# The entry of the second layer in pairs of blocks, seven half products in place of eight

## The edit

Two blocks now make a pair. The pair's 256 x 1024 rows and the 1024 x 936 weights are each cut into 2 x 2 parts, and the 256 x 936 result comes from seven products of parts (four matmuls of 468 columns each) in place of eight, by the scheme of Strassen and Winograd. VectorE forms four sums of weight parts once (T1 to T4), four sums of row parts for each pair (S1 to S4) and seven sums out of PSUM for each pair (U2, U3, U4 and the four results); ScalarE copies the first product out of PSUM. The scaling of the first expert's row goes from VectorE to ScalarE, and the gain is two operations over 512 columns in place of eight over 128. The rows' work runs one step further ahead of the projection (block s+3 in step s), the transposes of a block two steps ahead and those of its heads two steps behind. GpSimd, ScalarE and VectorE have a new order within a step. The sums of weights lie where slices of the next stage's weights and rows were loaded ahead, so two of the four slices and the second group of rows are loaded after the last product. The diff is cut to the orders of the engines and the new functions; left out are SyncE's stores, which follow the new steps (the last three loads behind them), names of semaphores and buffers (the transposed rows have four buffers for two, the outgoing heads two for four), and the heads' buffer numbers.

```diff
+    HW = NW // 2
...
+    PAIRS = NB // 2
+    SUMS = ("U2", "U3", "C11", "C22", "U4", "C12", "C21")
...
+        w_sums = [arena(g, at, 4, HW) for at in (KD * 512, KD * 512 + 4 * HW, 2 * KD * 512 + 2 * KD * P)]
...
+        B = dict(B11=w[:, lo, left], B21=w[:, hi, left], B22=w[:, hi, right], T3=w[:, lo, right], T1=w_sums[0], T2=w_sums[1], T4=w_sums[2])
+
+        def A(j):
+            even, odd = xT[:, 2 * j % 4, :, :], xT[:, (2 * j + 1) % 4, :, :]
+            s = {f"S{n + 1}": x_sums[:, n, :, :] for n in range(4)}
+            return dict(A11=even[:, lo, :], A12=even[:, hi, :], A21=odd[:, lo, :], A22=odd[:, hi, :], **s)
+
+        TERMS = dict(P1=("A11", "B11"), P2=("A12", "B21"), P3=("S4", "B22"), P4=("A22", "T4"), P5=("S1", "T1"), P6=("S2", "T2"), P7=("S3", "T3"))
+        HELD = dict(P1=0, P6=1, P7=2, P2=3, P5=0, P4=1, P3=2)
+        order = lambda j: ("P1", "P6", "P7", "P2", "P5", "P3", "P4") if j else ("P1", "P2", "P6", "P7", "P5", "P3", "P4")
+        products = lambda j, p: 7 * j + order(j).index(p) + 1
+        sums = lambda j, s: 7 * j + SUMS.index(s) + 1
...
             @block.gpsimd
             def _(pool):
@@ -1828,14 +1852,14 @@
                 for i in range(RING):
                     gather(i)
                 for s in STEPS:
-                    if inside(s + 1):
-                        pool.wait_ge(msx, s + 2)
-                        nc.gpsimd.tensor_tensor(small(s + 1, RSX), small(s + 1, MSX), half[:], ALU.pow).then_inc(rsx, 1)
-                    if inside(s + 2):
-                        pool.wait_ge(msy, s + 3)
-                        nc.gpsimd.tensor_tensor(small(s + 2, RSY), small(s + 2, MSY), half[:], ALU.pow).then_inc(rsy, 1)
-                    if RING <= s + 5 < NB:
-                        gather(s + 5)
+                    if inside(s + 3):
+                        i = s + 3
+                        pool.wait_ge(msy, i + 1)
+                        nc.gpsimd.tensor_tensor(small(i, RSY), small(i, MSY), half[:], ALU.pow).then_inc(rsy, 1)
+                        if RING <= i + 3 < NB:
+                            gather(i + 3)
+                        pool.wait_ge(msx, i + 1)
+                        nc.gpsimd.tensor_tensor(small(i, RSX), small(i, MSX), half[:], ALU.pow).then_inc(rsx, 1)
 
             @block.tensor
             def _(pe):
@@ -1847,16 +1871,40 @@
                         mm = nc.tensor.transpose(px[:, k // 4, (k % 4) * P:(k % 4 + 1) * P], xn[:, i % 2, k * P:(k + 1) * P], g.square[:, C_ID, :])
                     mm.then_inc(xT_done, 1)
 
-                def project(i, n):
-                    c0, c1 = HALF[n]
-                    if i == 0 and n == 0:
-                        pe.wait_ge(g.entry_loaded, 128)
-                    pe.wait_ge(xT_ready, i + 1)
-                    if i >= 2:
-                        pe.wait_ge(nat_ready, i - 1)
-                    for k in range(KD):
-                        mm = nc.tensor.matmul(pp[i % 2][:, n, 0:c1 - c0], xT[:, i % 2, k, :], w[:, k, c0:c1], start=(k == 0), stop=(k == KD - 1))
-                    mm.then_inc(proj_done, 1)
+                def multiply(j, p):
+                    if p == "P1":
+                        pe.wait_ge(xT_ready, 2 * j + 1)
+                        if j == 0:
+                            pe.wait_ge(g.entry_loaded, 128)
+                        else:
+                            pe.wait_ge(summed, sums(j - 1, "U4"))
+                    elif p == "P6":
+                        pe.wait_ge(x_sums_ready, 3 * j + 1)
+                        if j == 0:
+                            pe.wait_ge(w_sums_ready, 1)
+                        else:
+                            pe.wait_ge(summed, sums(j - 1, "C21"))
+                    elif p == "P7":
+                        pe.wait_ge(x_sums_ready, 3 * j + 2)
+                        if j == 0:
+                            pe.wait_ge(w_sums_ready, 2)
+                        else:
+                            pe.wait_ge(summed, sums(j - 1, "C12"))
+                    elif p == "P2" and j:
+                        pe.wait_ge(summed, sums(j - 1, "C11"))
+                    elif p == "P5":
+                        pe.wait_ge(copied, j + 1)
+                    elif p == "P3":
+                        pe.wait_ge(x_sums_ready, 3 * j + 3)
+                        pe.wait_ge(summed, sums(j, "U3"))
+                    elif p == "P4":
+                        pe.wait_ge(summed, sums(j, "U2"))
+                        if j == 0:
+                            pe.wait_ge(w_sums_ready, 3)
+                    a, b, to = A(j)[TERMS[p][0]], B[TERMS[p][1]], pp[HELD[p]]
+                    for k in range(4):
+                        mm = nc.tensor.matmul(to[:, 0:HW], a[:, k, :], b[:, k, :], start=(k == 0), stop=(k == 3))
+                    mm.then_inc(product, 1)
...
 
-                keep_clock(nc, g, pq[:, 0, :], 20)
+                keep_clock(nc, g, pq[:, 0, :], 22)
                 for s in STEPS:
-                    if s == 0:
-                        keep_clock(nc, g, pq[:, 0, :], 2)
-                    if inside(s):
-                        project(s, 0)
-                    if inside(s + 1):
-                        turn(s + 1)
-                    if inside(s):
-                        project(s, 1)
-                    if inside(s - 1):
-                        turn_heads(s - 1)
+                    j = s // 2
+                    todo = [] if not inside(s) else order(j)[4:] if s % 2 else order(j)[:4]
+                    for n, p in enumerate(todo):
+                        multiply(j, p)
+                        if n == 0 and inside(s + 2):
+                            turn(s + 2)
+                        if n == (1 if s % 2 else 2) and inside(s - 2):
+                            turn_heads(s - 2)
+                    if not todo:
+                        if inside(s + 2):
+                            turn(s + 2)
+                        if inside(s - 2):
+                            turn_heads(s - 2)
...
-                def natural(i):
+                def scaled(i):
                     u = i % RING
-                    act.wait_ge(proj_done, 2 * i + 2)
-                    if i >= RING:
-                        act.wait_ge(heads_stored[u], 16 * 6 * (i // RING))
-                    nc.scalar.activation(nat[:, u, 0:512], pp[i % 2][:, 0, :], ACT.Copy)
-                    nc.scalar.activation(nat[:, u, 512:NW - IH], pp[i % 2][:, 1, 0:NW - 512 - IH], ACT.Copy)
-                    nc.scalar.activation(nat[:, u, NW - IH:NW], pp[i % 2][:, 1, NW - 512 - IH:NW - 512], ACT.Copy, scale=IH ** -0.5 * ID ** -0.5).then_inc(nat_ready, 1)
+                    act.wait_ge(gathered[u], 32 * (i // RING + 1))
+                    nc.scalar.activation(y1[:, u, :], y1[:, u, :], ACT.Copy, scale=g.route[:, i, 2:3].bitcast(F32)).then_inc(y_scaled, 1)
+
+                def copy_first(j):
+                    act.wait_ge(product, products(j, "P1"))
+                    if j:
+                        act.wait_ge(summed, sums(j - 1, "C11"))
+                    nc.scalar.activation(first[:], pp[HELD["P1"]][:, 0:HW], ACT.Copy).then_inc(copied, 1)
...
                     u = i % RING
+                    act.wait_ge(rotated, i + 1)
+                    nc.scalar.activation(nat[:, u, NW - IH:NW], nat[:, u, NW - IH:NW], ACT.Copy, scale=IH ** -0.5 * ID ** -0.5)
+                    if i >= 2:
+                        act.wait_ge(heads_stored[(i - 2) % RING], 16 * 6 * ((i - 2) // RING + 1))
                     act.wait_ge(heads_done, i + 1)
...
                 for s in STEPS:
-                    if inside(s - 1):
-                        natural(s - 1)
-                    if inside(s + 1):
-                        norm(s + 1)
+                    if inside(s + 3):
+                        scaled(s + 3)
+                    if inside(s) and s % 2 == 0:
+                        copy_first(s // 2)
+                    if inside(s + 3):
+                        square(y1, y_ready, s + 3, SSY, ssy)
+                        square(xb, x2_ready, s + 3, SSX, ssx)
+                        norm(s + 3)
                     if inside(s - 2):
                         heads(s - 2)
-                    if inside(s + 2):
-                        square(y1, y_ready, s + 2, SSY, ssy)
-                        square(xb, x2_ready, s + 2, SSX, ssx)
...
             @block.vector
             def _(v):
...
 
+                def sum_of_w(n):
+                    if n == 1:
+                        V.tensor_tensor(B["T1"], B["T3"], B["B11"], ALU.subtract)
+                        v.drain()
+                    elif n == 2:
+                        V.tensor_tensor(B["T2"], B["B22"], B["T1"], ALU.subtract).then_inc(w_sums_ready, 1)
+                    elif n == 3:
+                        V.tensor_tensor(B["T3"], B["B22"], B["T3"], ALU.subtract).then_inc(w_sums_ready, 1)
+                        v.drain()
+                    elif n == 4:
```

(163 more changed lines are left out.)

3 lines of the change are left out of this document (1 added, 2 removed).

## The computation

```python
y = einsum('nkd,nk->nd', ys, weights)            # two expert rows for each token
x = x + ga2 * rmsnorm(y, ln2_post)               # x2, stored
xn = rms_norm(x, norm_gain_2)                    # stored transposed for the later columns
proj = xn @ w_in_2                               # here the columns of qb, kb, vb, iq, ik, iw: 512+64+64+256+32+8 = 936
qb, kb = partial_rope(qb, 16), partial_rope(kb, 16)
iq, ik = partial_rope(iq, 8), partial_rope(ik, 8)
iw = iw * (8 ** -0.5 * 32 ** -0.5)
```

## Where the time went without the edit

| what | value |
|---|---|
| time, median of 3 | 4260.94 us (4257.38 to 4262.87) |
| the profiled execution's own time | 4260.3 us |
| its span | 4258.5 us |
| mean granted TensorE clock (share of full speed) | 0.982 |
| TensorE busy over the span | 4079.5 us (96%) |
| VectorE busy over the span | 2481.7 us (58%) |
| ScalarE busy over the span | 1811.9 us (43%) |
| first and last projection matmul of the entry | 1885.2 and 2111.3 us |

### One profiled run, no edit

The page is one execution under the profiler, slowest core; times in us unless marked ns, Lnnn a source line. Parts: engine busy times, 40 slices in busy tenths (PEclk is TensorE's granted clock), DMA queues, the critical chain, the costliest instruction groups (busy, mean ns, idle before and its releaser), DMA issues. The chain is left out here.

```text
span 4258.5 us, 68619 instructions
## 1 busy us (share of the span) xinstructions
PE 4079.5 (96%) x24687; PEld 2874.9 (68%) x24687; DVE 2481.7 (58%) x6089; ACT 1811.9 (43%) x3556; POOL 1074.9 (25%) x978
## 2 busy tenths in 40 slices
PE   7999999999999999999999999999879989999998
PEld 6777777777743333345456688988768878887775
DVE  3654545454453333336489877878957666556665
ACT  1243434343411111123268677775348767770000
POOL 0011111111125555532142344444642121000000
PEclk9899999999999999999999999999989999999999
DMA  9876656575536787648554644544563242114331
GB/s 277 272 220 185 212 150 219 171 210 175 169 135 260 267 293 254 258 139 258 153 149 116 165 143 134 148 128 131 158 179 103 57 109 69 57 63 141 131 103 65
DMA packets 662017, 705.17 MB, mean 166 GB/s; under 512 B 195904, under 2 KB 514848, under 8 KB 648752
## 3 DMA queue, kind: packets, MB, share of 16 engines
q1 hardware_dynamic: 570192, 495.68, 38.4%
q0 software_dynamic: 62016, 176.33, 12.0%
q10 hardware_dynamic: 29472, 28.78, 2.0%
HBM read 769.71 MB, written 135.36 MB: 213 GB/s over the span
## 5 line engine op out<-in xcount | busy, mean ns | idle before, releaser
L472 PE MATMUL f_ring<-f_hT,f_win 128*128 128x128 f32 x3072 | 362.0, 280 | 7.8 <-issue 4.3
L472 PEld LDWEIGHTS f_ring<-f_hT,f_win 128*128 128x128 f32 x3072 | 354.7, 196 | 12.8 <-issue 8.2
L1524 PE MATMUL e_ph<-e_gateup,e_rowsT 128*64 128x512 f32 x1536 | 341.9, 598 | 3.0 <-DVE e_rowsT L1692 2.3
L2385 ACT ACTIVATE l_rank<-l_score,l_trial 128x2048 bf16<-128x2048 f32 (+1 forms) x186 | 296.4, 1593 | 25.0 <-DVEq L2492 10.5
L2329 PE MATMUL l_dot<-arena 128*128 128x256 f32 x1272 | 290.1, 384 | 11.5 <-ACT l_dot L2403 10.0
L2329 PEld LDWEIGHTS l_dot<-arena 128*128 128x128 f32 x1272 | 243.9, 192 | 48.0 <-issue 12.4
L2970 DVE CUSTOM_DVE_ANT_0 sparse_scores<-sparse_s,arena 128x512 f32<-128x512 f32 (+3 forms) x320 | 185.4, 608 | 147.2 <-PE sparse_s L124 130.4
L392 POOL TENSOR_TENSOR f_small<-f_small,f_half 128x1 f32<-128x1 f32 (+1 forms) x80 | 51.6, 645 | 864.2 <-DVE f_small L970 269.4
L1524 PEld LDWEIGHTS e_ph<-e_gateup,e_rowsT 128*64 128x64 f32 x1536 | 107.9, 137 | 201.5 <-issue 195.2
L584 PE MATMUL f_ring<-arena,f_trio 128*128 128x512 f32 x512 | 225.6, 597 | 3.1 <-DVE f_trio L1041 3.0
L480 PE MATMUL f_ring<-f_win,f_hT 128*128 128x512 f32 x512 | 223.1, 593 | 3.8 <-issue 3.8
(11 more groups left out here) (510 smaller groups left out, 8992.0 us busy)
## 6 DMA issues: line engine op xcount, KB each, us to landing
f_win<-in_w_in SPq DMA_DIRECT2D x64, 2048.0 KB, 9.1
arena<-in_w_in SPq DMA_DIRECT2D x144, 512.0 KB, 3.9
f_win<-in_w_in SPq DMA_DIRECT2D x128, 256.0 KB, 5.0
mid_ys<-e_out SPq DMA_DIRECT2D x48, 512.0 KB
arena<-in_w_ada SPq DMA_DIRECT2D x20, 1024.0 KB, 11.2
f_win<-in_w_in SPq DMA_DIRECT2D x16, 1024.0 KB, 6.9
mid_gzT<-l_out SPq DMA_DIRECT2D x64, 256.0 KB, 4.0
arena<-mid_gzT SPq DMA_DIRECT2D x16, 1024.0 KB, 8.5
```

Source lines behind the costliest of these rows:

```text
L472: mm = nc.tensor.matmul(to[:, c * P:(c + 1) * P], w[:, k, c * P:(c + 1) * P], hT[:, k, :], start=(k == 0), stop=(k == KD - 1))
L1524: mm = nc.tensor.matmul(ph[lane_cols(lane), t % 2, :], xT[:, k, lane_cols(lane)], wgu[:, stream(t, lane), :, k, :], start=(k == 0), stop=( ...
L2385: last = nc.scalar.activation(unread_by_act[:, 0:WIDE[b]], score(b), ACT.Sign, bias=of_block(trial, b).bitcast(F32), scale=-1.0, accum_out ...
```

## Timing with the edit

New time over old: 1.0072, so slower.

The changed kernel takes 4292.4 us (median of 3, 4290.55 to 4292.49) against 4260.94: a ratio of 1.0072, 95% interval 1.0058 to 1.0086. It is slower by 31.5 us. The profiled execution has a span of 4290.6 us. TensorE's busy time fell (4070.2 us, 95%, against 4079.5) and VectorE's rose (2528.4 us against 2481.7).

The account below looks back on a forecast made before the run. The prediction took TensorE to bound the entry before the change, and VectorE's work and order of waits after it. The start's +22 us and the last two pairs' -6 gave +16: 4277 us, range 4256 to 4297.

Parts of the forecast that it names:

- Seven products save 3.2 us in a pair: TensorE's projection matmuls: seven products in place of eight leave 7/8 of 206.0 us, 25.8 us less, 3.2 for each pair.
- VectorE's work in a pair grows to 19.6 us: VectorE in each pair: 17 us busy, plus 6.8 for PSUM and row sums, less about 4.2 given back.
- the wide gain: VectorE in each pair: gain in two wide operations per block, with the scaling moved to ScalarE, gives back about 4.2 us.
- A pair takes about 29 us, TensorE idles: Each pair: 19.6 us VectorE busy, 1.3 waiting, some 6 for loops, 2 for drains and squares; TensorE needs 25.4.
- the two hand-over loops: Both steps of a pair: norm waits for VectorE's mean, VectorE's next combination for ScalarE's head copies and scaling; some 6 us.
- The last two pairs gain 6 us: End of the entry: pairs gain nothing until the last two, whose rows are all loaded; minus 6 us.
- The start costs 22 us: Start of the entry: about 11 us later, some 8 idle before the second turn, 3 for the granted clock; +22 us.
- The two weight sums: Start of the entry: two sums of weight parts, about 2.2 us each, lie in the path ahead of the first product.
- The way to the other side: Whole entry: VectorE's waits overlap, TensorE stays the bound; 26 us saved, 14 lost at the start, about 4249 us; faster 0.15.

## Afterwards

### Why the prediction was right, and where it was short

The prediction was slower, 4277 us with a range to 4297; 4292.4 was measured. The direction and its reason held, the size did not: 16 us of loss were forecast and 31.5 measured.

**The main cause.** Seven products in place of eight save nothing while rows are still coming in, and the start and the stage behind pay for them. TensorE needs less time, 25.7 us for a pair of blocks against 28.7, but the pair lasts as long as before, 28.4 to 28.8 us, and 29.7 to 29.8 where the clock fell. A loop of waits sets it: VectorE takes the last mean, GpSimd the root, ScalarE norms, copies the heads out and only then scales the row for which VectorE's next combination waits (2.7 us idle in a pair), and TensorE's turn, the transposes of the normed rows, waits for the norm (5.5 us). With the same work, the scaling moved between ScalarE's two squares and the mean ahead of the rotation, a pair took 26.2 us, the entry (from the first filler matmul, whose result nobody reads, to the start of the last projection matmul) 248.6 us instead of 272.1 (before: 248.4), and the kernel 4266.8 us instead of 4292.4. The sum of VectorE's work was not the cause: it was 21.0 us in that pair too.

The loss adds up so, against the same stretches of the kernel before: 25 us in the start, up to block 4's turn, 3 in the five pairs behind it, 5 gained in the last two pairs, and 8 lost behind the entry.

**Seven products save 3.2 us in a pair.** Right in kind: TensorE's busy time in a pair fell by 2.95 us. It is idle time now.

**VectorE's work in a pair grows to 19.6 us.** Measured 21.1. Sums out of PSUM took 0.63 to 0.65 us, as priced (0.63). The row sums took 0.69 us each, not 0.61: half the time of a 1024-column addition is too little for 512 columns. 17.6 us, not 17, were there before in such a pair. And the wide gain gave back less than forecast: before, it kept VectorE busy for 4.3 us in a pair (sixteen times its mean of 0.342 us would be 5.5, but the operations overlap), and it does for 2.6 now; with the scaling's 1.5 us that is 3.3 and not 4.2. The Trainium skill, "VectorE: DVE Perf Modes", section "The TRN2 errata — SBUF-src ops pay a fixed extra latency per instruction", gives a float32 tensor_tensor of N columns as (N + 151) / 0.96 ns. For 512 that is 691 ns, and the trace agrees with 692.

**A pair takes about 29 us, TensorE idles.** Right in length, and the loops are there, but that the terms add up so well is luck: VectorE was forecast busy for 19.6 us of a pair and held up for 9.3, and it was busy for 21.1 and held up for 7.7. Too large were the 6 us for the two hand-over loops: VectorE waits 2.7 us for the scaled row and 1.3 ahead of the residual, 1.2 for a product and 0.5 for a square, and the rest of the 7.7 us is drains and short gaps. Putting the mean ahead of the rotation, which should have opened the second loop, left the pair at 27.5 to 27.9 us (one at 29.4): the wait moved to the even step. Only with the scaling out of the loop did both open. Five pairs took 146.5 us, 29.3 each with what the lower clock cost.

**The last two pairs gain 6 us.** TensorE is busy for all of 47.8 us there, as forecast; the same stretch of the kernel before took about 52.4. That is 4.6 us less: the first turn and product ran partly at the lower clock (1.34 and 4.79 us for 1.04 and 3.30).

**The start costs 22 us: 11 until the first product, 8 idle behind it, 3 for the clock.** Measured: 34.7 us from the first filler to the first product instead of 22.3, 12.5 more, with 11.0 us idle ahead of block 1's turn. From the first product to block 4's turn it took 43.5 us, and the same stretch of the kernel before 31.0, again 12.5 more, with 5.75 us idle ahead of block 2's turn and 4.85 ahead of block 4's. One block more is worked through ahead of the first product, and from block 0's turn to block 1's the trace shows 12.1 us; no run took that step of lead away alone. The order of the work explains the smaller part: the reordered kernel's start was 7 us shorter and still 18 longer than before. Filler matmuls in all gaps but the last took 6.2 us off the entry: about 3 in the start, as forecast, and 3 in the later pairs, which the prediction did not count. The two weight sums named as part of the path took 2.1 us each (forecast 2.2). Moving them into VectorE's waits did not bring the first turns forward, since the two first products had been put ahead of block 1's turn as well, so what they cost the path is not shown.

**What the prediction left out.** It ended at the last product. The entry grew by 23.7 us against 16 forecast, and 8 more us came behind it. Of those about 5 are the price of the loads that had to wait for the sums of weights: with these loads alone moved, the kernel before took 4265.9 us instead of 4260.9 (1.3 to 9.4 us more, by the interval). They fell on the moment in which the next stage issues its own first loads. The diff showed that move; the prediction has no term for it and does not ask with what the loads would collide. The reordered kernel, with the entry as short as before, took 4266.8 us beside 4261.8 for the kernel before, again 5.0 more. What the other 3 us or so are stays open: from the next stage's second unit to the end, all seven other profiled executions took 2 to 8 us longer than the one of the kernel before, also that of the kernel before with the loads moved (7.5), and whether this is scatter or a further price of the loads is not shown.

**The way to the other side**, 4249 us if TensorE stayed the bound, needed an order that the change did not have. Even with it the kernel took 4266.8 us: the five pairs gained 12 us and the last two 6, the start lost 18, not 14, and the loads cost about 5.

### What to carry to other kernels

When work is taken off the bounding engine and put on others, add up a full round of the order, not the busy shares: which engine waits for whose last instruction in each step, and what stands in its queue ahead of the answer. Work whose input has been ready for long, such as a scaling of gathered rows, belongs in a hole of its engine and not behind the instruction that closes the step. Count also what a deeper pipeline costs at its start: here the first product came 12.5 us later with one more block ahead of it, about one serial round (12.1 us). And a buffer borrowed from the next stage is paid where the loads that it pushes back land.

### What the hardware showed that was not expected

The granted clock fell after short gaps, and not after all of them. In the kernel after, TensorE's idle times ahead of the even turns were these, with the product behind the turn:

```profile
1968.89 1.09 PE L1871 MATMUL b_px<-square,b_xn 128*128 128x128 f32 x8 [2.34 <-ACT b_xn L1954]
1969.82 5.00 PE L1906 MATMUL b_pp<-arena,b_xT_sums 128*128 128x468 f32 x8
...
1998.69 1.09 PE L1871 MATMUL b_px<-square,b_xn 128*128 128x128 f32 x8 [2.40 <-ACT b_xn L1954]
1999.62 3.31 PE L1906 MATMUL b_pp<-arena,b_xT_sums 128*128 128x468 f32 x8
```

A gap of 2.34 us was followed by a product of 5.00 us (mean granted clock 0.65) and one of 2.40 us by a product of 3.31 us, at the full 2.4 GHz (1.00). Such a drop to 1.2 GHz made the pair 29.8 us long instead of 28.8. The Trainium skill, "TensorE: Matmul & The Clock Gate", section "What's actually happening", says that "the default state is throttled, and activity releases the throttle"; by that rule, the trace agrees, with the turn behind 11.0 us of idle at 1.97 us (granted clock 0.50) and not 1.04.

The issue of a load can hold an engine: issued while the pushed-back loads were in flight and the 16 DMA engines nearly always 90% busy or more, one load of 8 KB took 14.25 us on ScalarE's queue (2.49 us in the kernel before, whose DMA engines were idle at that moment), and ScalarE's next instruction began right behind it, 0.04 us later.
